# Expert weight loads of a mixture-of-experts layer: 4 KB pieces in place of whole 16 and 8 KB rows

## The diff under test

Both loads of expert weights in the main path get the argument `max_dma_last_dim=4096`, which cuts each contiguous run into pieces of 4 KB. Destination, order, queue, semaphores and bytes are the same. An `egu` load (128 partitions x 16 KB) becomes 512 pieces in place of 128, an `edn` load (128 x 8 KB) 256 in place of 128.

```diff
             def gate_up_of(e):
-                sp.dma_start(egu[e % NBUF], gu_rows(e)).then_inc(ld_gu[e % NBUF], 16)
+                sp.dma_start(egu[e % NBUF], gu_rows(e), max_dma_last_dim=4096).then_inc(ld_gu[e % NBUF], 16)

             def down_of(e):
-                sp.dma_start(edn[e % NBUF], dn_rows(e)).then_inc(ld_dn[e % NBUF], 16)
+                sp.dma_start(edn[e % NBUF], dn_rows(e), max_dma_last_dim=4096).then_inc(ld_dn[e % NBUF], 16)
```

## The program it belongs to

```python
for e in range(N_EXPERTS):                 # 32
    ye = (jax.nn.silu(hf @ w_gate[e]) * (hf @ w_up[e])) @ w_down[e]
    y = y + combine[:, e:e + 1] * ye       # combine: top-1 group of 4, top-2 experts in it
```

## Where the time went without the edit

| | |
|---|---|
| median of three runs | 670.44 us (668.9 to 671.14) |
| span of the profiled execution | 668.4 us |
| PE busy | 601.0 us, 90% of the span |
| DVE, ACT, POOL busy | 251.0, 191.9, 88.7 us |
| DMA packets, bytes | 24348, 166.52 MB |
| SyncE's queue (q1) | 17264 packets, 146.36 MB, 54.4% of 16 engines' span |
| GpSimd's queue (q0) | 6320 packets, 16.92 MB, 6.5% |
| mean granted TensorE clock | 0.969 of full speed |

### One profiled run, no edit

One profiled execution on the slowest core, in us unless ns is written; L12 is line 12 of the kernel. 1 busy time (PEld: TensorE's weight loads), 2 busy tenths in 40 slices (PEclk: granted clock), 3 DMA queues, 4 the chain that ended last, 5 costly groups with the idle time before them and its releaser, 6 DMA issues.

```text
span 668.4 us, 9410 instructions
## 1 busy us (share of the span) xinstructions
PE 601.0 (90%) x3859; PEld 419.1 (63%) x3859; DVE 251.0 (38%) x536; ACT 191.9 (29%) x439; POOL 88.7 (13%) x125
## 2 busy tenths in 40 slices
PE   4999999999989899978999889999999999999920
PEld 4868787777878676665788773444555555555500
DVE  4733355737548356645334951111111111111106
ACT  4340724322334624547443310111111111111110
POOL 5000000011574200001000120121111111110010
PEclk9999999999999889999899899999999999999975
DMA  8120131111226490038599659999999999999448
GB/s 303 49 94 23 61 141 49 43 64 64 94 91 232 150 425 24 1 137 344 219 414 398 232 172 359 419 424 425 428 422 425 423 427 425 426 423 423 176 159 357
DMA packets 24348, 166.52 MB, mean 249 GB/s; under 512 B 4752, under 2 KB 5328, under 8 KB 11120
## 3 DMA queue, kind: packets, MB, share of 16 engines
q1 hardware_dynamic: 17264, 146.36, 54.4%
q0 software_dynamic: 6320, 16.92, 6.5%
q10 hardware_dynamic: 720, 2.62, 1.0%
HBM read 154.74 MB, written 17.43 MB: 258 GB/s over the span
## 4 chain that ended last, share of the span: by engine, by line
PE 70%; DMA 11%; DVE 7%; ACT 5%; issue 3%; POOL 2%; SPq 2%; POOLq 0%; ACTq 0%; DVEq 0%
PE twin L2236 14%; PE twin L1734 7%; PE twin L1736 7%; PE twin L1735 7%; PE twin L2256 7%; DMA edn<-in_w_dn 6%; PE twin L2207 5%; PE twin L1993 3%; PE twin L1994 3%; PE twin L1995 3%; DMA yg<-ye_dram 2%; PE twin L2225 2%; DMA X<-in_x 1%; PE twin L2074 1%; DVE xsT L1669 1%
## 5 line engine op out<-in xcount | busy, mean ns | idle before, releaser
L2236 PE MATMUL twin<-egu,xsT 128*64 128x512 f32 x512 | 113.4, 595 | 7.1 <-DVE xsT L1669 5.2
L1734 PE MATMUL twin<-wH,hH 128*128 128x512 f32 x240 | 97.4, 406 | 0.0
L1736 PE MATMUL twin<-wH,hL 128*128 128x512 f32 x240 | 94.0, 392 | 0.0
L1735 PE MATMUL twin<-wL,hH 128*128 128x512 f32 x240 | 93.9, 391 | 0.0
L2236 PEld LDWEIGHTS twin<-egu,xsT 128*64 128x64 f32 x512 | 40.6, 137 | 68.8 <-issue 68.2
L1675 DVE TENSOR_TENSOR hs<-sil,twin 128x256 f32<-128x256 f32 x16 | 6.7, 421 | 161.1 <-ACT sil L1062 161.1
L2256 PE MATMUL twin<-edn,hTs 128*64 128x512 f32 x256 | 58.1, 593 | 1.8 <-ACT hTs L1066 1.1
L2207 PE MATMUL twin<-ident 128*128 128x128 f32 x484 | 58.2, 281 | 0.0
L2207 PEld LDWEIGHTS twin<-ident 128*128 128x128 f32 x484 | 56.9, 197 | 0.0
L1062 ACT ACTIVATE sil<-twin 128x256 f32<-128x256 f32 x16 | 6.1, 384 | 163.3 <-PE twin L2236 163.3
L1734 PEld LDWEIGHTS twin<-wH,hH 128*128 128x128 f32 x240 | 45.4, 189 | 10.7 <-issue 1.8
(11 more groups left out here) (318 smaller groups left out, 841.4 us busy)
## 6 DMA issues: line engine op xcount, KB each, us to landing
egu<-in_w_gu SPq DMA_DIRECT2D x32, 2048.0 KB, 35.2
edn<-in_w_dn SPq DMA_DIRECT2D x32, 1024.0 KB, 38.7
win<-in_w_main SPq DMA_DIRECT2D x12, 1024.0 KB, 5.1
Kc<-in_cache_kt SPq DMA_DIRECT2D x8, 1024.0 KB, 8.1
Vc<-in_cache_v SPq DMA_DIRECT2D x8, 1024.0 KB, 7.8
X<-in_x SPq DMA_DIRECT2D x10, 512.0 KB, 8.1
yg<-ye_dram SPq DMA_DIRECT2D x5, 1024.0 KB, 8.9
woin<-in_w_out SPq DMA_DIRECT2D x3, 1024.0 KB, 5.1
```

The costliest lines, as they stand in the source:

```text
L1734: pe.matmul(bank[i][:, :], hH[:, d, i, :], wH[k][:, cs], start=(d == 0), stop=False)
L1735: pe.matmul(bank[i][:, :], hH[:, d, i, :], wL[k][:, cs], start=False, stop=False)
L1736: ins = pe.matmul(bank[i][:, :], hL[:, d, i, :], wH[k][:, cs], start=False, stop=(d == DC - 1))
L2236: ins = pe.matmul(bank[2 + q][CAP * j:CAP * j + CAP, :], xsT[q][:, c, j * CAP:(j + 1) * CAP], egu[places[j]][:, c, :], start=(c == 0), sto ...
```

## On the chip

Change in run time: +0.95%.

| | before | after |
|---|---|---|
| median of seven runs | 670.44 us (665.8 to 672.0) | 675.74 us (673.73 to 677.03) |
| span of the profiled execution | 668.4 us | 673.7 us |
| DMA packets | 24348 | 40733 |

The kernel with pieces of 4 KB is slower: the ratio is 1.0095 with a 95% interval of 1.0068 to 1.0122, which is 6.4 us of 670.44.

What follows compares the result with a forecast made beforehand. The DMA engines were taken to bound the kernel where the change acts: 166 us of weight loading growing by 7% would add 12 us, of which about two thirds, 8 us, was taken, giving 678 us, range 668.5 to 686 us.

Steps and rivals of the forecast that it cites:

- That the DMA engines bound the stage, and slower loads cost their delay: Expert stage, about 415 to 608 us: DMA share 1.01 at 424 to 426 GB/s; slower loads cost their whole delay.
- That the number of pieces lowers the rate: Expert weight loads: same bytes in 24,576 pieces in place of 8,192; the rate at 4 KB decides, 397 against 425 GB/s.
- How large: 8 us, from a row of 397 GB/s: Expert stretch: x's reload at 232 to 238 us gave 7% less rate, 12 us; about two thirds taken, 8 us.
- this 7%: Weight loads: rate loss read from 397 against 425 GB/s, applied to 166 us, giving 12 us.
- The share of the weights: Expert stretch of 193 us: weights about 86% of the bytes, so 166 us of it would grow.
- That faster loads could win back only some 3 us: Expert stage: a pair takes about 16.9 us against 16.2 where TensorE sets it, so faster loads regain some 3 us.
- That SyncE's longer issues are hidden: SyncE's queue: more pieces lengthen issues and fill the queue sooner, but its long backlog hides that.
- The way to the other side: Expert stage: smaller pieces speed gathers and scatters, edn waits shrink 3 us, 667 us; chance of over 0.3% faster 0.13.

## Review

### Why the prediction was right

The main cause of the measured outcome: each added piece costs its DMA engine 9 to 11 ns (a piece of 4 KB takes 160 ns, a row of 16 KB 612 and not 640), and the engines are full while the experts run, so the kernel, with 1,024 more pieces for each pair of experts, lost 6.4 us.

**That the DMA engines bound the stage, and slower loads cost their delay.** Right. In the expert stage the 16 engines have a busy share of 1.01 before and 1.03 after, and the rate fell from 424 to 410 GB/s. TensorE's waits for weights grew by 5.1 us, the span by 5.3 us. With half of the down weights left out, so that the engines had room, the expert stage took 236.9 us in the profile of each, with whole rows and with pieces of 4 KB: without the full engines the pieces cost it nothing. (The medians of the whole kernels were 663.55 and 666.50 us, with overlapping intervals of 0.9909 to 0.9950 and 0.9921 to 0.9980 of the time before; where that difference comes from is open.)

**That the number of pieces lowers the rate.** Right, shown by sizes. Pieces of 8, 4, 2 and 1 KB in place of whole rows gave ratios of 1.0011, 1.0095, 1.0216 and 1.0531; the loss is about 6.2 us for each 1,000 pieces added to a pair of experts, or 7.6 ns of the kernel's time for each piece that an engine gets. Cutting only the gate-up loads (768 added pieces) gave 1.0085, only the down loads (256) 1.0020.

**How large: 8 us, from a row of 397 GB/s.** The sum came near (ratio 1.0095, 6.4 us), but its evidence was bad. The prediction read 397 GB/s from 232 to 238 us as the rate of rows of 4 KB. The same stretch of the kernel after, in which no load differs, shows 421 GB/s. Split finely, the kernel before has these stretches:

```profile
232.00:234.00 2.00, 2.00 (x7) 1.52 (x7) 1.22 (x5) 0.67 (x4) 0.00 (x0) 0.50 0.94 330
234.00:236.00 2.00, 2.00 (x6) 1.59 (x5) 0.74 (x3) 0.14 (x2) 0.00 (x0) 0.50 1.04 416
236.00:238.00 2.00, 2.00 (x11) 1.32 (x12) 0.37 (x1) 0.26 (x1) 0.00 (x0) 0.65 1.07 444
```

The rows were indeed mostly of 4 KB (451 of the 516 data packets; the other 65, of 8 KB, came after 236 us), with a median of 159 ns a packet, as in the change. But in the first two microseconds the engines were not yet full and single packets took up to 735 ns, and that start, and not the size of the rows, pulled the mean down to 397. From 234 to 236 us, with rows of 4 KB alone, the rate was 416. Taken at its full 7% the row would have given 12 us, twice the measured loss; cutting it to two thirds, on the ground that the stretches at 424 already hold 4 KB rows of the gathers, came near by luck, since no row gave that fraction. The measured fall of the rate is 3.3%, and 3.3% of the 166 us that the prediction took for the weights is 5.5 us. The term that was too large is this 7%. The share of the weights was a little low: gathers and scatters move 10.5 MB in 16 pairs (1,280 token rows of 4 KB each way), so the weights are 6.29 of 6.95 MB of a pair, 91% and not 86%.

**That faster loads could win back only some 3 us.** Somewhat low: with half of the down weights not loaded the kernel was 4.8 us faster (interval 3.3 to 6.1 us).

**That SyncE's longer issues are hidden.** Right. After the change the chain of waits goes through SyncE's issues for 31 us at a stretch, which looks like the cause. With pieces of 8 KB SyncE arrived late as well (it waited 36 us for gate-up buffers in place of 98), and the time was that of before. And at 1 and 2 KB the engines' share stayed over 1, and the rates of 343 and 384 GB/s are nearly those that the pieces' own times give (48 ns for 1 KB, 86 ns for 2 KB, on 16 engines); a queue that starves the engines would leave less.

**The way to the other side**, that small pieces let the gathers and scatters through sooner and so save 3 us. They do get through sooner: a gather lands in 7.5 us in place of 10.6 and a scatter in 8.5 in place of 14.5. (That the two queues take turns at smaller pieces fits this, and no run shows it.) But neither was waited for (TensorE's waits on gathers are 0.7 and 0.8 us in all), so it paid for nothing.

### What to carry to other kernels

Where the DMA engines are full, the number of pieces is a cost in proportion, here 9 to 11 ns of an engine for each, so rows of 8 and 16 KB were best left whole; where the engines had room, the pieces cost the stage nothing. A rate is read from a stretch only after splitting it, to see that the engines are full in all of it; better still is the time of a single piece. A chain that runs through blocked issues is judged by the engines' share: at 1.0 here the engines were the cause, not the queue. Loading earlier helps only if a buffer comes free earlier too, and it must keep clear of a transfer that is waited for.

### What the runs showed of the hardware

- One packet on SyncE's queue took, by the median from 430 to 600 us, 48, 86, 160, 309, 612 and 912 ns for 1, 2, 4, 8, 16 and 24 KB: about 38 ns for each KB and about 8 ns beside.
- The same 16 KB rows in loads of 32 partitions (and 8 KB rows in loads of 64) moved 215 GB/s where loads of 128 partitions moved 423, with the engines' busy share at 1.00: the share does not tell a slow transfer from a fast one. The kernel took 857.35 us.
- The landing time of GpSimd's transfers follows the piece size of the other queue. Gathers: 7.1, 7.0, 7.5, 8.7, 10.6 and 16.5 us beside pieces of 1, 2, 4, 8, 16 (with some of 8) and 24 KB; scatters 7.2, 7.5, 8.5, 10.9, 14.5 and 24.0 us. For a transfer that is waited for beside a bulk load, small pieces in the bulk load might be worth their 9 to 11 ns; no run here tests it.
- A share over 1 grew with the number of packets (1.01, 1.03, 1.04, 1.06 from 520 to 560 us with whole rows, 4, 2 and 1 KB): packets overlap in the records, the more the smaller they are, so a share of 1 is not an exact mark of full engines.
